# Full-row operands, opening products on zeros, a later first pair, and weights turned by transposes in an eight-core hybrid attention layer

### Which function is being tuned?

```
n = RMSNorm(h)                                    # h: 512 tokens x 1024
q_f,k_f,v_f,f_logit,q_d,k_d,v_d = n @ W_in
# group A: 8 forgetting heads of 64
qf, kf = rms_norm(heads(q_f)), rms_norm(heads(k_f))
logit = qf kf^T * fox_scale + C[t] - C[s],  C = cumsum(log sigmoid(f_logit + b_f))
o_f = softmax(where(frame_causal, logit)) @ vf
# group B: 8 differential heads, each of two halves of 32
l = rms_norm(q half) rms_norm(k half)^T * diff_scale + relative bias
o_d = (softmax(l1) - lam * softmax(l2)) @ vd, then a per-head RMSNorm, scaled
h += concat(o_f, o_d) @ W_out
h += PEER(RMSNorm(h))        # 8 heads, top 16 of 128x128 experts, gathered rows
h += sigmoid(RMSNorm(h) @ W_gate) * (p @ W_ple)
```

### Which lines change?

TensorE begins with twelve products of a zeroed tile. Matmuls that read 64 or 40 of the 128 rows read all 128, with zeros (or zeroed weights) in the others; their operands get own tiles or are cleared first. The first forgetting pair's scores, turning and values, and the query steps before it, stand some chunks later; differential scores one chunk later. The differential weights are scaled in place by VectorE, turned by transposes into one bank per tile, and the two halves are added by two reductions, where a matmul by a signed diagonal did both. The four copies of the forgetting outputs become one. The mask loads stand apart, a weight block is loaded earlier, and two early pieces of the first expert query weights go back to the one load.

```diff
-        q_low = sb_at("q_low", [P, PAIRS, P], early_at + 4 * SEQ * 4, early_end, F32R)
+        q_low = sb_at("q_low", [P, 2, PAIRS, P], early_at + 4 * SEQ * 4, early_end, F32R)
...
+        e_rows = sb_at("e_rows", [P, SEQ], early_at + 7 * SEQ * 4, early_end, F32R)
...
-        EARLY_CHUNKS = (5, 7)
-        SCORE_AT, TURN_AT = 2, 7
+        WARM_UP = 12
+        SCORE_AT, TURN_AT = 3, 7
+        BIAS_AT = 3
...
                 load_block(K_BLOCK + 2)
+                load_block(K_BLOCK + 3)
                 sp.dma_start(f_mask[:], own_masks[0]).then_inc(mask_in, 16)
-                sp.dma_start(d_mask[:], own_masks[1]).then_inc(mask_in, 16)
+                load_block(K_BLOCK + 4)
+                sp.wait_ge(q_ps, 1)
+                load_block(K_BLOCK + 5)
                 sp.wait_ge(rel_moved, 16)
...
+                sp.dma_start(d_mask[:], own_masks[1]).then_inc(d_in, 16)
+                load_out_weights(0)
...
-                        sp.wait_ge(hot_ready, 2)
                         load_keys(1)
-                        for c in EARLY_CHUNKS:
-                            load_first_query(c, c + 1)
...
+                nc.gpsimd.memset(head_hot[:].bitcast(F32), 0.0).then_inc(filled, 1)
+                nc.gpsimd.memset(e_ones[:].bitcast(F32), 0.0).then_inc(filled, 1)
-                pool.wait_ge(filled, 5)
-                nc.gpsimd.memset(head_hot[OWN:P, 0, :].bitcast(F32), 1.0).then_inc(ones_ready, 1)
+                for row in (OWN, OWN + LOW_AT):
+                    nc.gpsimd.memset(e_ones[row:row + 1].bitcast(F32), 1.0).then_inc(ones_ready, 1)
...
+                pool.wait_ge(hot_ready, 2)
+                nc.gpsimd.memset(e_rows[:].bitcast(F32), 0.0).then_inc(e_zero, 1)
...
+                    if n == 1:
+                        pool.wait_ge(c_moved, 5)
+                        nc.gpsimd.memset(q_low[:].bitcast(F32), 0.0).then_inc(q_zero, 1)
+                    if BIAS_AT <= n < BIAS_AT + PAIRS:
...
+                pe.wait_ge(filled, 1)
+                for k in range(WARM_UP):
+                    t = nc.tensor.matmul(banks[:, ROW_BANK, :], w_f_parts[:, 0, :],
+                                         w_f_parts[:, 0:4, :].rearrange("p c n -> p (c n)"), start=True, stop=True)
+                t.then_inc(warmed, 1)
 
...
-                    nc.tensor.matmul(banks[:, MEAN_BANK, :], head_hot[OWN:P, 0, :], c_rows[OWN:P, :], start=True,
-                                     stop=False)
+                    nc.tensor.matmul(banks[:, MEAN_BANK, :], e_ones[:], e_rows[:], start=True, stop=False)
...
-                        nc.tensor.matmul(banks[:, S_BANKS[n % 2], :], head_hot[0:LOW_AT + HEADS, n, :],
-                                         c_rows[0:LOW_AT + HEADS, :], start=False, stop=True).then_inc(s_done, 1)
+                        nc.tensor.matmul(banks[:, S_BANKS[n % 2], :], head_hot[:, n, :], c_rows[:], start=False, stop=True).then_inc(s_done, 1)
                         return
                     pe.wait_ge(s_max, score_of(n))
                     pe.wait_ge(q_parts, 6)
                     m = n - PAIRS
                     for g in range(2):
-                        s = slice(g * HEAD, (g + 1) * HEAD)
                         pe.wait_ge(k_low_rows, 2 * m + g + 1)
                         nc.tensor.matmul(banks[:, S_BANKS[g], :], q_high[:, g, m, :], k_parts[:, g, :], start=True,
                                          stop=False)
-                        nc.tensor.matmul(banks[:, S_BANKS[g], :], q_low[s, m, :], k_parts[s, g, :], start=False,
+                        nc.tensor.matmul(banks[:, S_BANKS[g], :], q_low[:, g, m, :], k_parts[:, g, :], start=False,
                                          stop=True).then_inc(s_done, 1)
 
                 def turn_weights(n):
 
 
-                    if n >= 2:
+                    if n >= PAIRS:
+                        pe.wait_ge(pT_ready, n)
+                    elif n >= 2:
                         pe.wait_ge(pT_ready, n - 1)
                     else:
                         pe.wait_ge(v_out, TILES)
                     for g in range(tiles_of(n)):
                         s = score_of(n, g)
+                        bank = PT_BANK + (n % 2 if n < PAIRS else g)
                         pe.wait_ge(diag_ready, s + 1)
                         for i in range(TILES):
-                            weights_of = p_sb[:, s % P_RING, i * P:(i + 1) * P]
-                            if n < PAIRS:
-                                t = nc.tensor.transpose(banks[:, PT_BANK + n % 2, i * P:(i + 1) * P], weights_of, ident)
-                            else:
-                                out_at = i * P + g * OWN
-                                t = nc.tensor.matmul(banks[:, PT_BANK + n % 2, out_at:out_at + OWN], weights_of,
-                                                     diag[:, s % 2, :], start=True, stop=True)
+                            t = nc.tensor.transpose(banks[:, bank, i * P:(i + 1) * P], p_sb[:, s % P_RING, i * P:(i + 1) * P],
+                                                    ident)
                         t.then_inc(pT_done, 1)
...
-                after(K_UNIT + 1, 2, own_forget)
-                after(K_UNIT + 1, 7, turn_queries)
+                after(K_UNIT + 1, 5, own_forget)
+                after(K_UNIT + 2, 1, turn_queries)
                 for n in range(2 * PAIRS):
                     u = K_UNIT + n
                     if n:
                         after(u + 1, 3, key_means, n)
-                    after(u + 2, (0 if n else 2) if n < PAIRS else SCORE_AT, pair_scores, n)
-                    after(u + 2, (6 if n else 7) if n < PAIRS else TURN_AT, turn_weights, n)
-                    if n < PAIRS:
+                    if n == 0:
+                        after(u + 2, 5, pair_scores, n)
+                        after(u + 3, 1, turn_weights, n)
+                        after(u + 3, 6, fox_values, n)
+                    elif n < PAIRS:
+                        after(u + 2, 0, pair_scores, n)
+                        after(u + 2, 6, turn_weights, n)
                         after(u + 3, 0, fox_values, n)
+                    else:
+                        after(u + 2, SCORE_AT, pair_scores, n)
+                        after(u + 2, TURN_AT, turn_weights, n)
...
-                act.wait_ge(filled, 1)
+                act.wait_ge(warmed, 1)
...
-                    if s >= PAIRS + 2:
-                        dve.wait_ge(pT_done, s - 1)
-                    nc.vector.tensor_scalar(diag[:, s % 2, :], ident2, inv[:, s:s + 1], sign[:], ALU.mult,
-                                            ALU.mult).then_inc(diag_ready, 1)
+                    nc.vector.tensor_scalar(p_sb[:, s % P_RING, :], p_sb[:, s % P_RING, :], inv[:, s:s + 1], sign[:],
+                                            ALU.mult, ALU.mult).then_inc(diag_ready, 1)
 
                 def weights_out(n):
                     dve.wait_ge(pT_done, score_of(n, tiles_of(n) - 1) + 1)
-                    if n >= PAIRS:
-                        dve.wait_ge(o_done, n - PAIRS + 1)
-                    nc.vector.tensor_copy(pT[:, n % PAIRS].rearrange("p i t -> p (i t)"),
-                                          banks[:, PT_BANK + n % 2, :]).then_inc(pT_ready, 1)
-
-                def fox_out(n):
-                    dve.wait_ge(o_done, n + 1)
-                    nc.vector.tensor_copy(oT[:, n, :], banks[:, O_BANK, n * OWN:(n + 1) * OWN]).then_inc(o_out, 1)
+                    if n < PAIRS:
+                        nc.vector.tensor_copy(pT[:, n].rearrange("p i t -> p (i t)"),
+                                              banks[:, PT_BANK + n % 2, :]).then_inc(pT_ready, 1)
+                        return
+                    dve.wait_ge(o_done, n - PAIRS + 1)
+                    for g in range(2):
+                        turned = banks[:, PT_BANK + g, :].rearrange("p (i a t) -> p i t a", a=2, t=OWN)
+                        t = nc.vector.tensor_reduce(pT[:, n - PAIRS, :, g * OWN:(g + 1) * OWN], turned, AX_X, ALU.add)
+                    t.then_inc(pT_ready, 1)
+
+                def fox_out():
+                    dve.wait_ge(o_done, PAIRS)
+                    nc.vector.tensor_copy(oT[:, 0:PAIRS, :].rearrange("p n t -> p (n t)"),
+                                          banks[:, O_BANK, 0:PAIRS * OWN]).then_inc(o_out, 1)
+
+                def pair_weights(n):
+                    for g in range(tiles_of(n)):
+                        score_max(n, g)
+                    for g in range(tiles_of(n)):
+                        weight_diag(n, g)
 
                 key_norm(0)
                 scale_queries()
                 sign_of_tiles()
                 spread_queries()
-                for n in range(1, 2 * PAIRS + 1):
-                    if 1 <= n <= 2 * PAIRS:
-                        for g in range(tiles_of(n - 1)):
-                            score_max(n - 1, g)
-                        for g in range(tiles_of(n - 1)):
-                            weight_diag(n - 1, g)
```

(85 more changed lines are left out.)

### What did one profiled run look like?

The page is one execution under the profiler, slowest core; times in us unless marked ns, Lnnn a source line. Parts: engine busy times, 40 slices in busy tenths (PEclk is TensorE's granted clock), DMA queues, the critical chain, the costliest instruction groups (busy, mean ns, idle before and its releaser), DMA issues.

```text
span 394.3 us, 5016 instructions; the slowest of 8 cores (388.2 to 394.3 us)
## 1 busy us (share of the span) xinstructions
PE 266.8 (68%) x1876; PEld 147.6 (37%) x1876; DVE 219.0 (56%) x564; ACT 104.5 (26%) x229; POOL 122.5 (31%) x103
## 2 busy tenths in 40 slices
PE   2999987999999999988748276423434343333665
PEld 2788454666677677545521021000001000000222
DVE  2632887555746561138299985479455444444442
ACT  3661422534557410121141311112015000000023
POOL 3003334455365000005417444332434423540000
PEclk9999989999989899999955555555555555555869
DMA  7989998469210829599999999999999999999950
GB/s 208 311 261 261 311 291 265 115 192 242 101 55 0 245 86 315 204 305 346 321 333 347 342 338 347 338 344 328 322 334 342 343 340 342 343 334 340 338 189 29
DMA packets 20968, 105.97 MB, mean 269 GB/s; under 512 B 2968, under 2 KB 3512, under 8 KB 12368
## 3 DMA queue, kind: packets, MB, share of 16 engines
q0 software_dynamic: 9360, 67.11, 50.2%
q1 hardware_dynamic: 11584, 38.54, 32.0%
HBM read 105.37 MB, written 0.27 MB: 268 GB/s over the span
## 4 chain that ended last, share of the span: by engine, by line
PE 41%; DMA 36%; DVE 16%; issue 5%; ACT 1%; POOL 0%; SPq 0%; DVEq 0%; POOLq 0%
DMA turned_ring<-in_experts,idx 22%; DMA query_ring<-in_experts,idx 13%; PE banks L814 7%; PE banks L568 6%; PE banks L628 3%; PE banks L629 3%; PE banks L630 3%; PE banks L634 2%; PE banks L974 2%; PE banks L636 2%; PE banks L635 2%; PE banks L704 2%; DVE k_parts L1386 2%; DMA w_raw<-in_w_blocks 1%; PE banks L714 1%
## 5 line engine op out<-in xcount | busy, mean ns | idle before, releaser
L548 POOL DMA_INDIRECT first_ring<-in_experts,idx x30 | 37.4, 1246 | 96.4 <-DVE idx L1585 48.9
L974 PE MATMUL banks<-first_ring,spread 128*32 128x256 f32 x240 | 31.1, 610 | 44.8 <-DVE spread L1647 44.7
L1637 DVE CUSTOM_DVE_ANT_0 first_ring<-x_dup,first_ring 128x1024 f32<-128x1024 f32 x30 | 36.6, 1223 | 27.3 <-DMA first_ring<-in_experts,idx 27.1
L511 POOL TENSOR_TENSOR w_lo<-w_raw,w_hi 128x1024 fp32r<-128x1024 f32 x12 | 29.1, 2433 | 68.0 <-ACT w_hi L993 68.0
L1142 ACT ACTIVATE act_z<-z 128x1 f32<-128x1 f32 x64 | 13.0, 203 | 131.7 <-DVE z L1637 130.5
L974 PE MATMUL banks<-turned_ring,spread 128*32 128x256 f32 x192 | 25.0, 616 | 30.6 <-DVE spread L1647 30.0
L1637 DVE CUSTOM_DVE_ANT_0 turned_ring<-x_dup,turned_ring 128x1024 f32<-128x1024 f32 x24 | 29.4, 1225 | 27.6 <-DMA turned_ring<-in_experts,idx 27.6
L548 POOL DMA_INDIRECT turned_ring<-in_experts,idx x23 | 25.0, 1087 | 33.2 <-PE banks L974 24.5
L974 PEld LDWEIGHTS banks<-first_ring,spread 128*32 128x32 f32 x240 | 5.9, 137 | 68.5 <-DVE spread L1647 67.8
L974 PE MATMUL banks<-query_ring,spread 128*32 128x256 f32 x80 | 10.8, 634 | 25.8 <-DVE spread L1647 25.8
L628 PE MATMUL banks<-nT_hi,w_hi 128*128 128x512 f32 x64 | 28.0, 437 | 0.0
(11 more groups left out here) (241 smaller groups left out, 546.4 us busy)
## 6 DMA issues: line engine op xcount, KB each, us to landing
w_raw<-in_w_blocks SPq DMA_DIRECT2D x15, 512.0 KB, 9.6
wq_sb<-in_w_q SPq DMA_DIRECT2D x4, 1024.0 KB, 11.9
w_o<-in_w_out SPq DMA_DIRECT2D x4, 1024.0 KB, 8.7
w_query_late<-in_w_query SPq DMA_DIRECT2D x2, 2048.0 KB, 13.1
x_sb<-in_x SPq DMA_DIRECT2D x4, 512.0 KB, 11.8
w_g_early<-in_w_gate SPq DMA_DIRECT2D x1, 2048.0 KB
x_raw<-in_x_t SPq DMA_DIRECT2D x3, 516.0 KB, 8.3
w_query<-in_w_query SPq DMA_DIRECT2D x1, 1536.0 KB, 8.7
```

Source lines behind the costliest of these rows:

```text
L511: nc.gpsimd.tensor_tensor(w_lo[:, s, :], w_raw[:, b % RAW_RING, :], w_hi[:, s, :].bitcast(F32), ALU.subtract).then_inc(lo_made, 1)
L548: nc.gpsimd.indirect_dma_start(out=gathered_rows(j, 0, 2 * D), out_offset=None, in_=experts, in_offset=bass.IndirectOffsetOnAxis(ap=idx[:, ...
L974: t = nc.tensor.matmul(banks[quarter(r), Y_BANKS[j // GROUP_PICKS], 0:QUARTER_D], spread[:, j % 2, :], gathered_rows(j, D + r * QUARTER_D, ...
L1637: nc.vector.tensor_tensor_reduce(out=rows_in, in0=x_dup[j // GROUP_PICKS][:], in1=rows_in, scale=1.0, scalar=0.0, op0=ALU.mult, op1=ALU.ad ...
```

### How fast was the old version?

| | before |
|---|---|
| median of 3 runs (lowest to highest) | 400.5 us (400.29 to 400.82) |
| the profiled execution, slowest core's span | 396.5 us, 394.3 us |
| spans of the cores | 388.2 to 394.3 us |
| TensorE busy, 0:40 / 40:60 / 60:80 / 80:100 | 32.8 in 40, 17.92, 17.53, 20.00 us |
| TensorE busy, 100:110 / 110:120 / 120:130 / 130:140 | 9.50, 9.59, 8.96, 10.00 us |
| granted TensorE clock in 40:60, 100:110, 110:120, 130:140 | 0.92, 0.90, 0.93, 0.83 |
| VectorE busy, 100:110 / 110:120 / 120:130 | 6.97, 5.56, 6.50 us |
| TensorE idle before: own sums (L763), query transposes (L750), first scores (L672) | 1.53, 1.24, 1.15 us |
| TensorE idle before differential scores (L683), four times | 0.50, 0.41, 0.26, 0.78 us |
| last query weights wait of TensorE (L644, ended by the load of wq_sb) | 0.29 us, at 48.5 |
| DMA share 30:40, 40:60 / 200:394 | 0.98, 1.00 / 0.93 |

### What happened to the run time?

The edit cost 1.1% of the run time.

The changed kernel took 405.38 us, median of 4 executions (404.72 to 406.77), where the kernel before took 400.66 (400.29 to 401.2): a ratio of 1.0111, 95% interval 1.0083 to 1.0138. The forecast was 388.5 us, 384 to 394. The ratio is of two of the four executions, as in the other two one die was over 1% longer than the other at a lower clock; but all four had the same trouble on one or two pairs of cores, and that trouble is the subject here.

What follows compares the result with a forecast made beforehand. TensorE's stream of products was taken to set the pace to about 160 us, its savings reaching the end nearly whole: 1.5 + 3 + 7 + 3 - 2.5 = 12 us, from 400.5 to 388.5 us, range 384.0 to 394.0.

Steps and rivals of the forecast that it cites:

- the first term: Start of the kernel: zero products while the first block loads save 2.7 us, part lost waiting for query weights; 1.5 us counted.
- a slower clock as the way to lose: Differential units: VectorE's loop becomes the limit and waits hold the clock low, giving about 403 us; chance of slower 0.03.
- Full rows: Products reading 64 rows: reading all rows saves some 0.35 us for each of 20, 7 us in all.
- Turned weights: Differential weights: two sets of four transposes take 1.2 us or less against 1.89 by the diagonal; 3 us over four pairs.
- The first pair: First forgetting pair: product chunks moved into waits of 1.24, 1.53 and 1.15 us and a lower-clock stretch give about 3 us.
- The differential units: Differential pairs: VectorE gains 1.5 us each, so waits of about 0.5 us before scores or turns; 2.5 us off, clock included.

### Why was the prediction wrong?

**The main cause of the measured outcome is the opening.** Twelve products on zeros made the first real products run at the upper clock level, and in most executions one or two pairs of neighbouring cores then ran at a low clock. In the one such execution that was profiled these cores fell to a granted clock of 0.81 at about 12 us and were back at the upper level only at about 171 us. Products took 0.263 us each there and not 0.227; the output projection, whose start ends the attention's stream of products, began at 165.9 us (mean of four such cores) where it began at 154.4 on the cores at the usual clock, and the slowest core sets the time. With only the opening taken out every core read 1.00 from 12 to 50 us and the changed kernel took 388.62 us, against 397.45 for the kernel before on the same chip (ratio 0.9777). With twelve opening products (in the changed kernel, in one without the stop behind them, and alone on the kernel before) 17 of 23 executions had such a pair, with a mean clock of 0.69 to 0.71; the changed kernel with none or four had it in 0 of 12, the kernel before in 0 of 21.

**The step that failed was the first term:** the forecast counted the opening as 1.5 us gained. As a gain it was worth nothing. Twelve first products took 3.2 us and not 5.4, but TensorE then waited 1.2 to 2.1 us for the forget weights. On the cores at the usual clock the last value product started at 34.9 us against 35.3, and the last query product at 48.8 to 49.9 us against 48.7 to 50.6; on two of these four cores it was the query weights' load that held it up, as forecast. The one execution of the changed kernel without a low pair took 391.06 us, and the three with the stop taken out 387.3 to 389.37, where the kernel with no opening takes 388.62. And it has a price the forecast did not have at all: on one chip the changed kernel took 391.06 us without a low pair and 399.74 to 403.88 with one or two. The forecast did name a slower clock as the way to lose, but put it on waits for VectorE in the differential units, at the lower level. The profile of before showed 1.00 and 0.50 and no stretch at 0.81, so nothing in it priced this; what it did show was that the slowest core sets the time, and that the opening touched the clock of all eight at once.

What the Trainium skill states fits in part. The page TensorE: Matmul & The Clock Gate, section Seeing it yourself, tells of a limiter that puts a whole die at 13/16 of the clock once a third core of it has begun dense products, and that all-zero operands don't trip it. By 13/16, or 0.8125, the level measured here, 0.81, agrees; and it began at about 12 us, some 5 us after the zero products had ended, on real ones. Here it came on two cores of a die and left the other two at 1.00 from 12 to 50 us, and the kernel before ran dense products on all eight cores in 21 executions without it; there the measurement decides. That the low clock seen here is that limiter is not shown.

**Full rows: right.** The forecast had 7 us from products that read 64 or 40 rows. The four differential score products of one pair of heads took 1.68 us from the first's start to the next product's before, 0.91 after (102.56 to 103.47). The three products of a mean square took 0.99 us and 0.1 more on the product ahead of them, and 0.68 after. A forgetting pair's scores took 1.60 us, with 0.1 on the product behind, and 1.20 after. Over 8 units, 4 differential and 4 forgetting pairs that is about 8 us of TensorE's time, by these spacings.

**Turned weights: right on TensorE.** Forecast 3 us for four pairs of heads; eight transposes take 1.13 us where the eight products by the diagonal took 1.89, so 0.76 for each pair.

**The first pair: wrong.** Forecast 3 us from putting its steps some chunks later. It took off no waiting: TensorE's idle time from 50 to 76 us, mean of the cores, was 4.5 us before and 4.4 without the opening. The waits for the query transposes and the first scores went, and one for the first keys' norm came. On core 0 of the changed kernel VectorE's forget chain itself ended 3 us later than before, and TensorE waited 2.11 us for the own sums (0.86 before) and 2.12 us for the first keys. VectorE in the changed kernel, core 0, beside GpSimd:

```profile
51.79 4.91 POOL L514 TENSOR_TENSOR w_lo<-w_raw,w_hi 128x1024 fp32r<-128x1024 f32 x2 [1.65 <-ACT w_hi L1009]
51.96 2.52 DVE L1318 TENSOR_SCALAR c_rows<-fz 8x512 fp32r<-8x512 f32 x1
...
54.51 2.73 DVE L1320 SCALAR_TENSOR_TENSOR c_rows<-fz,c_rows 8x512 fp32r<-8x512 f32 x1
```

Before, on this core, the first of these steps took 2.44 us beside a GpSimd split and the second 0.68, with GpSimd done; now GpSimd splits two weight blocks one after the other, the earlier block load having brought them together, and the step takes 2.73. The other cores bear this out: over eight cores each of the kernel before, the changed one and the one without the opening, the second step took 0.68 us on all 13 where GpSimd had finished its split when the step began and 2.73 to 2.81 on all 11 where it had not. No run changed this overlap alone.

**The differential units: the wait was foreseen, its place and size were not.** The forecast took off 2.5 us for VectorE and the clock. The waits alone cost more: TensorE's idle time from 100 to 153 us, mean of the cores, was 2.1 us before and 6.6 without the opening. The clock there did not get worse, 0.97 in both. VectorE's work did grow, by about 1.1 us a pair (from 0.31 to 0.55 us for each of two scalings, and from 0.69 for one copy to 1.28 for the two reductions). But TensorE waits at the start of a unit, 2.33 us in two of them, because the bank it is to write holds keys that aren't normalised yet. The changed kernel, core 0, all on one chain:

```profile
103.24 0.39 PE L696 MATMUL banks<-k_parts,q_low 128*128 128x512 f32 x1
...
105.69 0.73 ACT L1095 ACTIVATE p_sb<-p_sb,small 128x512 f32<-128x512 f32 x1 [0.38 <-DVE small L1430]
...
106.41 1.98 ACT L1009 CAST w_hi<-w_raw 128x1024 fp32r<-128x1024 f32 x2
108.30 0.59 ACT L1079 ACTIVATE k_ri<-banks 128x512 f32<-128x512 f32 x1
108.92 0.63 ACT L1081 ACTIVATE k_ri<-k_ri 128x512 f32<-128x512 f32 x1
...
109.58 0.69 DVE L1382 TENSOR_TENSOR kT<-banks,k_ri 128x512 f32<-128x512 f32 x1 [2.29 <-ACT k_ri L1081]
...
110.33 0.76 PE L642 MATMUL banks<-nT_hi,w_hi 128*128 128x512 f32 x1 [2.33 <-DVE kT L1382]
```

From the last score product to the next unit's first product 7.1 us pass (103.24 to 110.33): VectorE's maxima, ScalarE's exponentials, two casts of 1 us that stand ahead of the keys' logarithm in its program, then logarithm, exponential and norm. TensorE's work in between had shrunk below that. With the scores back after chunk 2, and no opening, these waits fell from 2.33 to 1.74 and 1.41 us, while waits before the scores came to 0.28 and 0.99; the time fell by 0.76 us, too little to call. So some 11 us of TensorE's work went (about 8 and 3), and without the opening the output projection began 5.3 us earlier (153.9 against 159.2, traces of two sets of executions): about half turned into waits. The whole gained 8.8 us there. The mean over the cores hides part of it: the last core to begin the projection began at 161.8 us before and at 154.7 without the opening, and the cores' spans lie closer (384.0 to 386.9 us, against 388.2 to 394.3 before). No run takes this part of the gain apart. That 388.62 us stands near the forecast 388.5 is luck: the forecast took 12 us off 400.5, and here 8.8 came off 397.45, with no waits saved at the first pair and 4.5 us of new waits in place of 2.5.

What stays open: why a pair of cores and not a die; why some executions escape; and whether it is the level at which the first real products start, or how long the cores have been at it together. Four opening products against twelve can't part the last two.

### What carries over to other kernels?

Read the granted clock of every core, in stretches, before pricing anything that changes when TensorE becomes busy; one pair of slowed cores sets the time of an eight-core program, and repeated executions are needed to see it. Products that only lift the clock must be weighed against the whole stage behind them: here they saved nothing that the times show, and a slowed pair cost 8 to 13 us on one chip. When TensorE's share of a unit shrinks, look for the chain of the other engines that spans the unit, and for work that stands in it without need.

### What did the runs show of the hardware?

- A granted clock of 0.81, held for some 160 us on cores 2 and 3 (and, with some stretches at 0.50, on 6 and 7), while the other two cores of each die had 1.00 in most of the stage. In other executions the mean clocks show any of the four pairs (0 and 1, 2 and 3, 4 and 5, 6 and 7). Products of 512 columns came 0.263 us apart there and 0.227 at 1.00.
- It depended on the opening: 17 of 23 executions with twelve products ahead, none of 33 with four or none.
- A product that reads 64 or 40 of the 128 rows, among products that read all, took 0.43 us and its neighbours about 0.1 us more each, against 0.23.
- A VectorE step of 8 x 512 elements took 0.68 us alone and 2.73 to 2.81 while GpSimd ran a 128 x 1024 subtraction.
